# Layer 1 scan: keys and queries multiplied in place per level

## The edit

The array `R_`, the copies `KC`, `QC`, `KF` and `QF` and their operations go. VectorE first makes, for each tile and direction, a tree of products of sibling blocks (64, 32, ... 1 products per head). At each level it multiplies half of the keys (and, in latent tiles, half of the queries) in place by the sibling block's product. GpSimd makes one product per latent tile and direction, queries times decays. The transpose of a tile's keys moves behind levels 0 and 1 of the next tile, and the outputs behind levels 2 and 3. The transpose shares a PSUM bank with the state product. The gates of tile n + 1 now wait for the transpose of tile n - 1, and stand ahead of the copy of that transpose in ScalarE's program. The silu of the queries and the gates of the first two tiles move into the projections, and the other silu into the scan. The diff, cut:

```diff
+                    if act_after and i in act_after:
+                        nc.scalar.wait_ge(pj_dve, bd + i // 2)
+                        nc.scalar.wait_ge(pj_act, ba + i // 2)
+                        act_after[i]()
...
-            project("hgrn_projections", jobs)
-            def act():
+            n_q, n_z = H, 2 * 2 * H
+            def queries_ready():
                 nc.scalar.activation(HQ, HQ, ACT.Silu)
-                nc.scalar.activation(SG, SG, ACT.Silu)
-            phase("hgrn_silu", act=act)
+            def first_gates():
+                for n in range(2):
+                    hgrn_gates(n)
+            project("hgrn_projections", jobs, act_after={n_q + 2: queries_ready, n_q + n_z + 2: first_gates})
...
+        def hgrn_gates(n):
+            for d in range(2):
+                z, ks = hg_decays(n, d), HKS[n % 2][d]
+                if n > 1:
+                    nc.scalar.wait_ge(hg["turn"], HG_0 + 2 * (n - 2) + d + 1)
+                ac(nc.scalar.activation(ks, z, ACT.Sigmoid, scale=-1.0))
+                ac(nc.scalar.activation(z, z, ACT.Sigmoid))
+                ac.settle()
+                for h in range(H):
+                    nc.scalar.activation(ks[:, h, :], ks[:, h, :], ACT.Copy, scale=OML[:, 4 * d + h:4 * d + h + 1])
+                    ins = nc.scalar.activation(z[:, h, :], z[:, h, :], ACT.Identity,
+                                               bias=LB[:, 4 * d + h:4 * d + h + 1], scale=OML[:, 4 * d + h:4 * d + h + 1])
+                ins.then_inc(hg["sig"], 1)
...
+            def products(n, d, j):
+                if j == 0:
+                    return decays(n, d)
+                n_j = P >> j
+                at = H * (P - 2 * n_j)
+                return FB[n % 2][d].rearrange("p h c -> p (h c)")[:, at:at + H * n_j].rearrange("p (h c) -> p h c", h=H)
+            def siblings(n, d, j, s):
+                return products(n, d, j).rearrange("p h (b s) -> p h b s", s=2)[:, :, :, s]
+            QSIDE, KSIDE = (1, 0), (0, 1)
...
+                def turn(n, d):
+                    nc.tensor.wait_ge(hg["fin"], per_tile(n, d))
+                    if n:
+                        nc.tensor.wait_ge(hg["done"], per_tile(n - 1, d))
+                    for h in range(H):
+                        mm = nc.tensor.transpose(heads(bk(d, 3)[:, :])[:, h, :], KS[n % 2][d][:, h, :], ident)
+                    mm.then_inc(hg["turn"], 1)
...
+                for n in range(NT):
+                    for l in range(2 if is_lat(n) else 0):
+                        for d in range(2):
+                            level(n, l, d)
+                    if n:
+                        for d in range(2):
+                            turn(n - 1, d)
+                    if n and not is_lat(n):
+                        for d in range(2):
+                            outputs(n - 1, d)
+                    for l in range(2, NL if is_lat(n) else 0):
+                        for d in range(2):
+                            level(n, l, d)
+                        if l < 4:
+                            outputs(n - 1, l - 2)
+                for d in range(2):
+                    turn(NT - 1, d)
+                for d in range(2):
+                    outputs(NT - 1, d)
...
+                nc.scalar.activation(SG, SG, ACT.Silu)
+                for n in range(NT):
+                    if 1 < n + 1 < NT:
+                        hgrn_gates(n + 1)
                     for d in range(2):
...
+                        if n and not is_lat(n):
+                            turned_keys(n - 1, d)
...
+            def turned_keys(n, d):
+                nc.scalar.wait_ge(hg["turn"], per_tile(n, d))
+                if n:
+                    nc.scalar.wait_ge(hg["out"], per_tile(n - 1, d))
+                nc.scalar.activation(KRT[d], heads(bk(d, 3)[:, :]), ACT.Copy).then_inc(hg["turncopy"], 1)
...
+                for n in range(CT, NT):
                     for d in range(2):
-                        lat = tile(n, d)[2]
-                        if is_lat(n):
-                            nc.gpsimd.wait_ge(hg["cr"], HG_0 + at_grow(n, LEVELS - 1, d))
-                            nc.gpsimd.wait_ge(hg["out"], HG_0 + 2 * (n - 1) + d + 1)
-                            nc.gpsimd.tensor_tensor(QF[d], HQ[:, :, lat], decays(n, d), ALU.mult).then_inc(hg["qfin"], 1)
-            def parts_of(n, d, l):
-                h2 = 1 << l
-                c, r = split(decays(n, d), l), split(R_[d], l)
-                near = h2 - 1 if d == 0 else 0
-                nb = c.shape[2]
-                full = [c[:, :, :, s, near:near + 1].to_broadcast([P, H, nb, h2]) for s in range(2)]
-                return c, r, full, (1, 0)[d], (0, 1)[d]
-            def grow_keys(n, d, l):
-                c, r, full, q, k = parts_of(n, d, l)
-                if l == 0:
-                    dv(nc.vector.memset(r[:, :, :, q, :], 1.0))
-                    dv(nc.vector.tensor_copy(r[:, :, :, k, :], full[q]))
-                    return
-                if is_lat(n):
-                    nc.vector.wait_ge(hg["att_used"], HG_0 + at_level(n, l, d))
-                    nc.vector.tensor_tensor(split(KC[d], l)[:, :, :, k, :], split(KS[n % 2][d], l)[:, :, :, k, :], r[:, :, :, k, :],
-                                            ALU.mult).then_inc(hg["kmul"], 1)
-                dv(nc.vector.tensor_tensor(r[:, :, :, k, :], r[:, :, :, k, :], full[q], ALU.mult))
-            def grow_queries(n, d, l):
-                c, r, full, q, k = parts_of(n, d, l)
-                if is_lat(n):
-                    nc.vector.wait_ge(hg["qk"], HG_0 + at_mult(n, l, d))
-                nc.vector.tensor_tensor(c[:, :, :, q, :], c[:, :, :, q, :], full[k], ALU.mult).then_inc(hg["cr"], 1)
+                        nc.gpsimd.wait_ge(hg["sig"], per_tile(n, d))
+                        if n >= CT + 2:
+                            nc.gpsimd.wait_ge(hg["out"], per_tile(n - 2, d))
+                        nc.gpsimd.tensor_tensor(QB[n % 2][d], HQ[:, :, tile(n, d)[2]], decays(n, d), ALU.mult).then_inc(hg["qk"], 1)
...
+                def next_products(n, d, j):
+                    dv(nc.vector.tensor_tensor(products(n, d, j + 1), siblings(n, d, j, 0), siblings(n, d, j, 1), ALU.mult))
+                def grown(x, n, d, j, side, other):
+                    v = split(x, j)[:, :, :, side, :]
+                    by = siblings(n, d, j, other)
+                    nb = P >> (j + 1)
+                    by = by.rearrange("p h (b a) -> p h b a", a=1).to_broadcast([P, H, nb, 1 << j])
+                    return nc.vector.tensor_tensor(v, v, by, ALU.mult)
...
-                        nc.vector.tensor_tensor(KF[d], KS[n % 2][d], R_[d], ALU.mult).then_inc(hg["fin"], 1)
...
+                    if not is_lat(n):
+                        for j in range(LEVELS):
+                            dv.settle()
+                            for d in range(2):
+                                ins = grown(KS[n % 2][d], n, d, j, KSIDE[d], QSIDE[d])
+                                if j < LEVELS - 1:
+                                    dv(ins)
+                                else:
+                                    ins.then_inc(hg["fin"], 1)
+                                next_products(n, d, j)
+                        if n:
+                            for d in range(2):
+                                states(n - 1, d)
+                        continue
+                    for j in range(LEVELS):
                         dv.settle()
                         for d in range(2):
+                            next_products(n, d, j)
+                    dv.settle()
+                    for d in range(2):
+                        merge(n, 0, d)
+                    for l in range(1, NL):
+                        j = l - 1
+                        for d in range(2):
+                            nc.vector.wait_ge(hg["att_used"], at_level(n, l, d))
+                            ins = grown(QB[n % 2][d], n, d, j, QSIDE[d], KSIDE[d])
+                            if l == NL - 1:
+                                ins.then_inc(hg["qfin"], 1)
+                            else:
+                                dv(ins)
+                            ins = grown(KS[n % 2][d], n, d, j, KSIDE[d], QSIDE[d])
+                            ins.then_inc(hg["fin" if l == NL - 1 else "cr"], 1)
+                        if l < NSM:
                             for d in range(2):
+                                merge(n, l, d)
+                        if l in (2, 3):
+                            states(n - 1, l - 2)
```

More of the change, by code:

```diff
@@ L1632, in program, with hg_pair @@
+            project("hgrn_projections", jobs, act_after={n_q + 2: queries_ready, n_q + n_z + 2: first_gates})
         HG_STEP = dict(sig="kk", cr="kq", qk="diff", att="exps", att_used="qe", fin="attn", qfin="qkd", turn="asm", turncopy="tfin", out="ks", done="rh", zero="kl", whole="vnp", kmul="vncopy")
         hg, HG_0 = {x: gd[y] for x, y in HG_STEP.items()}, 2 * NT
```

(180 more changed lines are left out.)

58 lines of the change are left out of this document (8 added, 50 removed).

## What the kernel has to compute

```python
def hg_prep(p):
    q = _heads(jax.nn.silu(p[1]), HG_HEADS)
    v = _heads(p[4], HG_HEADS)
    for d in range(2):
        z = _heads(p[2 + d], HG_HEADS).astype(F32)
        logf = jnp.logaddexp(jnp.log(lbd), jnp.log1p(-lbd) + jax.nn.log_sigmoid(z))
        dirs.append(((1.0 - lbd) * jax.nn.sigmoid(-z), logf))      # keys, log decay
...
G = jnp.cumsum(logf.reshape(B, H, N, C, dk), axis=3)
def step(S, inp):
    q_i, k_i, v_i, G_i = inp
    dec = jnp.exp(jnp.where(tri, G_i[:, :, :, None, :] - G_i[:, :, None, :, :], -jnp.inf))
    A = jnp.einsum('bhtd,bhsd,bhtsd->bhts', q_i, k_i, dec)
    o = jnp.einsum('bhtd,bhde->bhte', q_i * jnp.exp(G_i), S) + jnp.einsum('bhts,bhse->bhte', A, v_i)
    G_last = G_i[:, :, -1]
    S = (jnp.exp(G_last)[..., None] * S
         + jnp.einsum('bhsd,bhse->bhde', k_i * jnp.exp(G_last[:, :, None] - G_i), v_i))
    return S, o
```

## Baseline

| | us |
|---|---|
| median of three runs | 2858.07 (2853.58 to 2864.16) |
| profiled execution | span 2852.9 |

### Its profile

One profiled execution on the slowest core, in us unless ns is written; L12 is line 12 of the kernel. 1 busy time (PEld: TensorE's weight loads), 2 busy tenths in 40 slices (PEclk: granted clock), 3 DMA queues, 4 the chain that ended last, 5 costly groups with the idle time before them and its releaser, 6 DMA issues. The chain is left out here.

```text
span 2852.9 us, 39460 instructions
## 1 busy us (share of the span) xinstructions
PE 2360.7 (83%) x16505; PEld 1258.2 (44%) x16505; DVE 944.9 (33%) x2150; ACT 463.7 (16%) x995; POOL 302.9 (11%) x320
## 2 busy tenths in 40 slices
PE   4888999788779499999999597799555949988896
PEld 2346557477757122222222265557444822222221
DVE  0035341577633311222211304600498242122123
ACT  1214111211121000000000103500442110000000
POOL 0000000132200401111010300000043020000000
PEclk9999998777889699999999699999767869999998
DMA  7310112400042299999999412011102349999995
GB/s 257 142 56 1 52 46 93 188 3 3 3 163 96 98 372 339 347 356 361 362 352 360 159 59 74 16 59 45 45 3 69 118 183 409 409 410 410 410 410 235
DMA packets 165690, 539.84 MB, mean 189 GB/s; under 512 B 14576, under 2 KB 49840, under 8 KB 159152
## 3 DMA queue, kind: packets, MB, share of 16 engines
q1 hardware_dynamic: 149920, 492.93, 45.3%
q0 software_dynamic: 7008, 24.12, 2.9%
q10 hardware_dynamic: 8624, 20.80, 2.1%
HBM read 519.46 MB, written 18.35 MB: 189 GB/s over the span
## 5 line engine op out<-in xcount | busy, mean ns | idle before, releaser
L453 PE MATMUL bank<-arena,ring 128*128 128x384 f32 (+1 forms) x704 | 246.2, 513 | 4.0 <-ACTq L2879 2.8
L2458 PE MATMUL bank<-ring,arena 128*64 128x512 f32 x896 | 212.0, 594 | 13.9 <-DMA ring<-in_moe_w_up_dram 13.9
L2443 PE MATMUL bank<-ring,arena 128*64 128x512 f32 x896 | 218.6, 609 | 5.4 <-DMA ring<-in_moe_w_gate_dram 4.1
L453 PEld LDWEIGHTS bank<-arena,ring 128*128 128x128 f32 x704 | 135.2, 193 | 113.9 <-issue 34.3
L483 PE MATMUL bank<-ring,arena 128*128 128x256 f32 (+1 forms) x800 | 170.4, 375 | 6.9 <-ACTq L2879 6.9
L444 DVE COPY arena<-bank 128x384 f32<-128x384 f32 (+4 forms) x60 | 30.3, 505 | 425.3 <-PE bank L453 233.0
L2688 DVE TENSOR_TENSOR arena<-arena,bank 128x512 f32<-128x512 f32 x32 | 21.9, 685 | 438.8 <-PE bank L2469 315.5
L483 PEld LDWEIGHTS bank<-ring,arena 128*128 128x128 f32 x800 | 151.1, 201 | 26.8 <-ACTq L2879 7.5
L2086 PE MATMUL bank<-ring,arena 128*128 128x256 f32 x640 | 142.2, 385 | 3.7 <-ACTq L2879 3.7
L2503 PE MATMUL bank<-ring,arena 128*64 128x512 f32 x512 | 135.4, 632 | 0.7 <-ACT arena L2590 0.7
L2580 ACT ACTIVATE arena<-bank 128x512 f32<-128x512 f32 x32 | 19.1, 597 | 709.7 <-PE bank L2443 709.7
(11 more groups left out here) (372 smaller groups left out, 3277.2 us busy)
## 6 DMA issues: line engine op xcount, KB each, us to landing
ring<-in_moe_w_gate_dram SPq DMA_DIRECT2D x112, 1024.0 KB, 10.6
ring<-in_moe_w_up_dram SPq DMA_DIRECT2D x112, 1024.0 KB, 11.6
ring<-in_moe_w_down_dram SPq DMA_DIRECT2D x64, 1024.0 KB, 9.0
arena<-in_moe_w_down_dram SPq DMA_DIRECT2D x64, 1024.0 KB, 18.4
ring<-in_w_mod_dram SPq DMA_DIRECT2D x48, 1024.0 KB, 8.1
ring<-in_odd_w_in_dram SPq DMA_DIRECT2D x16, 1024.0 KB, 7.5
arena<-in_moe_w_gate_dram SPq DMA_DIRECT2D x16, 1024.0 KB, 18.7
arena<-in_moe_w_up_dram SPq DMA_DIRECT2D x16, 1024.0 KB, 19.9
```

The costliest lines, as they stand in the source:

```text
L453: mm = nc.tensor.matmul(bk[:, 0:b_ - a], lhs(k), rhs(k, a, b_), start=k == 0, stop=k == kb - 1)
L2443: mm = nc.tensor.matmul(G_[half(hf), :], xl[:, k, :], columns(g, kk, hf), start=k == 0, stop=k == KB - 1)
L2458: mm = nc.tensor.matmul(U_[half(hf), :], xl[:, k, :], columns(u, kk, hf), start=k == 0, stop=k == KB - 1)
```

## Forecast, written ahead of the run

VectorE was taken to bound the kernel where the change acts. Savings of 19 + 5 + 6 + 5 = 35 us, all on the path, gave 2823 us, between 2809 and 2840 us; faster by over 0.5% with a chance of 0.91.

## On the chip

Faster: a run takes 1.4% less time than it did.

The changed kernel took 2818.97 us (median of four runs, 2817.69 to 2825.43) against 2859.35 us before (four runs, 2853.58 to 2864.16), a ratio of 0.986 with a 95% interval of 0.9841 to 0.9878: 40 us faster, by the interval 35 to 45.

A forecast was written before the change was run, and what follows sets the result against it.

The forecast's parts named there:

- undisturbed multiply: VectorE in the scan: a half-tile multiply in place takes 0.41 us undisturbed, a pair 0.76 us.
- the gain as operations removed: Latent tile: 12 `R_`, 14 `c`, 12 `KC` multiplies, four level-0 operations, two `KF` go; 28 half-tile multiplies, 14 small products come.
- A level at 2.1 us: Latent tile: four in-place multiplies and the merges take some 2.1 us with TensorE's turn in between; seven levels 15 us.
- The feared round trip of 5 us a level: Strongest way to the other side: VectorE and TensorE wait in turn, 42 us a tile, kernel ends at 2885 us; slower 0.03.
- The wait behind the gates, 5 us in a tile: Latent tile, behind level 2: ScalarE's two gate directions precede the outputs' copy; TensorE and VectorE stand still some 5 us.
- The sum of the latent tiles, 24 us: Four latent tiles: 26.5 us a tile, 4.7 us less each, 19 us together, about 5 us more in the last.
- The context tiles, 6 us: Two context tiles: each falls from 14 to 20 us of work to about 10, less a similar wait; together 6 us.
- The start, 5 us: Scan's start: of VectorE's 9.74 us wait for silu and gates 5 us go; barrier and GpSimd's memsets stay.
- eight banks absorb the gates: Projections: the gates moved there hold ScalarE for some 17 us, which eight banks absorb.
- The end, "stays as it is": Scan's end: VectorE's last wait, 4.52 us for the outputs, stays unchanged.

## Looking back

### Why the prediction came out right in total, and where its steps missed

The forecast was 2823 us, 35 us less than before; the kernel took 2818.97 us, and the scan alone shrank by 35.24 us. That the sum fits so well is partly luck, since several terms were off and their errors cancel: the earlier start brought 3.4 us more than forecast and the end cost 2.85 us that were not forecast.

**The main cause.** VectorE bounds the scan, and it was busy 49.0 us less there (142.43 to 93.43 us). The larger part of that, 27.4 us, is not operations left out: it is multiplies and copies of VectorE that used to run beside multiplies of GpSimd, of which the change leaves 8 of 64. With 62 of GpSimd's products cut small in the old kernel, and not one VectorE instruction less, VectorE's multiplies of `R_` fell from 593 to 443 ns and those of `KF` from 1395 to 683 ns, and the scan shortened by 17.7 us, half of the change's 35.2 us. With 48 multiplies of GpSimd added to the new kernel, for which nothing waits, its scan grew by 10.25 us. The other half comes from VectorE's new program together with the earlier gates. The old scan with the small GpSimd products takes 155.3 us, the new scan with its gates outside the projections 147.1 us, and the whole change 137.7 us: 17.7, 8.2 and 9.4 us. The new program has only 16 operations less, 224 for 240, but its products of sibling blocks are small (241 ns on average) and the `KF` multiplies are gone: VectorE was busy 21.5 us less by it (115.0 to 93.5 us). Only 8.2 us of that came through, because VectorE's idle time grew from 40.2 to 53.6 us, most of all by the wait behind ScalarE's gates that is treated below.

The prediction priced an undisturbed multiply rightly (0.41 us) and so got a good sum, but it told the gain as operations removed. In a latent tile 44 operations go and 42 come, so the count alone could not have brought it. The table beside the prediction had the mean of 593 ns and the median of 417 ns, and the prediction did not ask what made the difference.

The Trainium skill says in "SBUF — State Buffer", section "Who interferes with whom", that a VectorE instruction with two inputs in SBUF contends with a GpSimd instruction that reads SBUF, and one with at most one SBUF input does not, outside the 2-port modes. The traces agree: `KF` (two SBUF inputs) took 1395 ns beside GpSimd and 683 ns without, state updates with one input in PSUM took 339 and 341 ns. By that page whoever starts first holds the ports for its whole instruction. The 0.95 us for a multiply that takes 0.41 us alone fits that, and so does `c`: of its 84 multiplies, behind or during which GpSimd's products start, the longest took 434 ns. But no run here varied the order of the starts.

**A level at 2.1 us.** The prediction put one level of a latent tile, four multiplies in place and the merges, at 2.1 us. It took 1.74 us: TensorE's turn hides behind the other direction's multiplies, and VectorE waits only 0.53 us in the last level. The feared round trip of 5 us a level never showed.

**The wait behind the gates, 5 us in a tile.** The prediction had VectorE and TensorE stand still for some 5 us while ScalarE made the next gates ahead of the copy that the outputs need. This term was mis-sized: the mechanism was right, but the wait was 8.3 and 8.4 us in tiles 3 and 4 (3.5 and 2.5 us in tiles 2 and 5). Copying the transposed keys first took 17.2 us off the scan. Of the 8.30 us, 3.57 pass before TensorE starts the outputs, and 4.73 are the outputs themselves, which it began at half clock after standing still for 5.00 us. The changed kernel in three stretches: start and end, length, busy us (and instructions) of TensorE's matmuls, its weight loads, VectorE, ScalarE and GpSimd, then TensorE's granted clock, the DMA share and GB/s:

```profile
2084.82:2089.82 5.00, 0.00 (x1) 0.01 (x1) 1.43 (x6) 4.94 (x14) 0.00 (x0) 0.50 0.01 3
2089.82:2093.18 3.36, 3.36 (x16) 3.36 (x16) 0.00 (x0) 0.43 (x1) 0.00 (x0) 0.50 0.00 0
2093.40:2096.40 3.00, 3.00 (x84) 2.84 (x84) 1.85 (x6) 0.00 (x0) 1.28 (x1) 0.98 0.00 0
```

The clock stood at 0.50 (1.2 GHz) in the idle stretch and in the first 3.36 us of work, where a pair of output matmuls took 0.64 us; at 0.98 a pair took 0.39 us. With the copy first the outputs began at the low level as well (0.50 over their first 2.7 us), so putting the copy first shortens that part and does not remove it.

**The sum of the latent tiles, 24 us.** It was 23.97 us: 5.5, 4.8, 4.1 and 9.6 us from the first to the last, where 4.7 us a tile and 5 us more in the last were forecast. The faster levels paid for the longer wait. In the forecast itself 22 us of work and a wait of 5 us were put down as 26.5 us; as 27 us they would have given 17 us for the four tiles in place of 19.

**The context tiles, 6 us.** They gave 8.69 us, but 3.01 us of that is the old kernel's wait for the gates of the second direction, which belongs to the start. The other 5.7 us are the 6 us forecast: the two tiles took 14.6 and 15.4 us before, not up to 20 us, and 7.7 and 13.7 us after, with a wait for outputs of 2.6 us in the second, less than assumed.

**The start, 5 us.** VectorE began 5.43 us earlier, but the term was mis-sized: the prediction counted the first wait alone, and the earlier gates took away the 3.01 us for the second direction too, 8.4 us together. With the gates and silus put back outside the projections the new kernel lost 9.35 us; the 0.9 us between the two are its loop, which waits for both directions before its first operation. That eight banks absorb the gates held: ScalarE was held for 16.9 us (17 forecast), and the projections kept their pace of 6.9 us to the copy.

**The end, "stays as it is".** The prediction left VectorE's last wait, for the outputs, at 4.52 us. This step failed: it grew by 2.85 us. Up to the first output matmul it grew by 1.44 us (0.97 to 2.41), because the two `KF` multiplies (3.4 us) had covered ScalarE's last copies and the first transposes. The other 1.41 us are the outputs themselves (3.55 to 4.96), which TensorE did at a granted clock of 0.80 before and of 0.58 after; it stood at 0.50 ahead of them in both. The timelines of the kernel before and of the changed one, each with its first output pair, at the low clock, and the first pair at the full clock:

```profile
2187.43 0.64 PE L1711 MATMUL bank<-arena 128*128 128x128 f32 x2
2188.99 0.39 PE L1711 MATMUL bank<-arena 128*128 128x128 f32 x2
```

```profile
2157.62 0.80 PE L1756 MATMUL bank<-arena 128*128 128x128 f32 x2 [1.07 <-ACT arena L1849]
2162.38 0.39 PE L1756 MATMUL bank<-arena 128*128 128x128 f32 x2
```

The old kernel with small GpSimd products, whose `KF` pair takes 1.29 us, shows both: its last wait is 6.68 us, 2.10 us up to the outputs and 4.58 us of them at 0.63. Why the clock rose later is not shown.

**What is left open.** The timed difference is 40 us (35 to 45) and the scan accounts for 35.2 us, at the edge of that. Runs of one kernel spread over 8 to 11 us, and the work ahead of the scan shifted by up to 13 us between the profiled executions (last projection copy at 2022.85 to 2035.78 us), while behind the scan the two differ by only 0.9 us; whether the other 5 us are more than that spread was not settled.

### What to carry to other kernels

Where VectorE bounds a stage, compare the mean of a group with its median: a mean well above it can be another engine's work beside it. Work moved to GpSimd is then not free for VectorE. The 62 products cut in the old kernel had cost it 27.4 us; at its own 0.42 us (0.68 for a whole tile) it would have made them in an estimated 28 us. A product added to the new kernel cost it 0.27 us for 0.42. Taking work off the bounding engine brings less than its busy time, here 17.7 us of 27.4 us, since waits that it covered come to light, at the end of the stage as well. When a wait is reordered (here a buffer that comes free only after a transpose), walk through the in-order program of every engine behind it: the gates of two directions ahead of two copies of 0.6 us cost 17 us over the scan.

### What was not expected of the hardware

A GpSimd multiply of 256 elements per partition, added in parallel and waited for by nobody, cost VectorE 0.27 us each, and in the old kernel a `KF` multiply of 683 ns took 1753 ns at the largest. Instructions of VectorE with an input in PSUM were untouched beside it: four state updates took 1.12 us with and without. A plain copy within SBUF, with a single input there, was touched all the same, 446 ns for 229 ns on average; a memset was not, 272 ns both times.
